# Branch products of a three-branch block as units of seven products of quarters

**Profile.** The page is one execution under the profiler, slowest core; times in us unless marked ns, Lnnn a source line. Parts: engine busy times, 40 slices in busy tenths (PEclk is TensorE's granted clock), DMA queues, the critical chain, the costliest instruction groups (busy, mean ns, idle before and its releaser), DMA issues.

```text
span 3303.0 us, 60784 instructions
## 1 busy us (share of the span) xinstructions
PE 3261.9 (99%) x25782; PEld 2995.1 (91%) x25782; DVE 1770.4 (54%) x3270; ACT 727.7 (22%) x1971; POOL 45.2 (1%) x83
## 2 busy tenths in 40 slices
PE   9999999999999999999999999999999999999999
PEld 7998889988999998888999997899879999988898
DVE  2545565414768651613455656666345566566652
ACT  1212211111011201011111225422131122253221
POOL 1000000000000000000000000000000000000000
PEclk9999999999999999999999999999999999999999
DMA  6453344453444303554444544333344545524432
GB/s 222 146 179 117 97 128 153 154 178 109 140 142 140 103 4 129 194 159 115 149 158 147 160 150 132 128 108 123 121 137 152 179 143 165 167 89 128 152 105 102
DMA packets 436203, 454.65 MB, mean 138 GB/s; under 512 B 25051, under 2 KB 412576, under 8 KB 435648
## 3 DMA queue, kind: packets, MB, share of 16 engines
q1 hardware_dynamic: 433344, 443.69, 42.3%
q0 software_dynamic: 2128, 5.19, 0.5%
q10 hardware_dynamic: 464, 1.90, 0.2%
HBM read 448.67 MB, written 2.10 MB: 136 GB/s over the span
## 4 chain that ended last, share of the span: by engine, by line
PE 96%; DVE 2%; ACT 1%; DVEq 1%; issue 0%; ACTq 0%; POOL 0%; POOLq 0%
PE bank L377 39%; PE bank L524 10%; PE bank L2247 9%; PE bank L315 5%; PE bank L558 5%; PE bank L2465 3%; PE bank L1872 3%; PE bank L1360 3%; PE bank L2357 1%; PE bank L2372 1%; PE bank L2393 1%; PE bank L2388 1%; PE bank L2382 1%; PE bank L2364 1%; PE bank L2376 1%; PE bank L2331 1%
## 5 line engine op out<-in xcount | busy, mean ns | idle before, releaser
L377 PE MATMUL bank<-xnT,ring 128*128 128x128 f32 (+1 forms) x4800 | 593.0, 280 | 2.2 <-ACT wk L1020 1.0
L377 PEld LDWEIGHTS bank<-xnT,ring 128*128 128x128 f32 x4800 | 575.9, 191 | 5.7 <-issue 4.4
L524 PE MATMUL bank<-xnT,ring 128*128 128x256 f32 x1536 | 343.0, 382 | 0.4 <-ACT G L430 0.4
L377 PE MATMUL bank<-hT,ring 128*128 128x128 f32 (+1 forms) x2816 | 339.0, 279 | 0.6 <-ACT G L405 0.5
L377 PEld LDWEIGHTS bank<-hT,ring 128*128 128x128 f32 x2816 | 330.2, 191 | 1.4 <-ACT G L405 1.4
L524 PEld LDWEIGHTS bank<-xnT,ring 128*128 128x128 f32 x1536 | 289.8, 191 | 40.3 <-ACT G L430 0.6
L2247 PE MATMUL bank<-xnT,ring 128*128 128x272 f32 (+1 forms) x1344 | 310.9, 390 | 0.0
L2247 PEld LDWEIGHTS bank<-xnT,ring 128*128 128x128 f32 x1344 | 252.6, 190 | 44.5
L442 DVE TENSOR_TENSOR ring<-ring 128x1024 f32<-128x1024 f32 x100 | 122.5, 1225 | 237.1 <-PE bank L377 194.0
L377 PE MATMUL bank<-G,ring 128*128 128x128 f32 (+1 forms) x1792 | 225.4, 279 | 0.0
L377 PEld LDWEIGHTS bank<-G,ring 128*128 128x128 f32 x1792 | 215.5, 191 | 0.0
(11 more groups left out here) (607 smaller groups left out, 4172.5 us busy)
## 6 DMA issues: line engine op xcount, KB each, us to landing
ring<-in_w_in SPq DMA_DIRECT2D x155, 2048.0 KB, 8.3
ring<-in_w_out SPq DMA_DIRECT2D x16, 3072.0 KB, 11.0
ring<-in_w_out SPq DMA_DIRECT2D x16, 2048.0 KB, 9.3
ring<-in_w_br SPq DMA_DIRECT2D x12, 2048.0 KB, 8.4
ring<-in_w_in SPq DMA_DIRECT2D x6, 512.0 KB, 8.0
G<-in_x POOLq DMA_DIRECT2D x2, 1024.0 KB, 8.9
wk<-in_pool_w POOLq DMA_DIRECT2D x2, 1024.0 KB, 9.2
out<-G SPq DMA_DIRECT2D x8, 256.0 KB, 2.3
```

Of the source, the lines that this page charges most:

```text
L377: mm = pe.matmul(out_, weights[:, k, :], x(k), start=(start and k == 0), stop=(k == HALF - 1), skip_group_check=True)
L524: mm = pe.matmul(bank[j][:, META:T], ring[:, s, k, j * P:(j + 1) * P], xnT[:, k, META:T], start=(k == 0), stop=(k == KT - 1))
```

**Timings so far.**

- timed runs, median (lowest to highest): 3311.01 us (3302.79 to 3314.41)
- profiled execution, span: 3303.0 us
- TensorE matmul busy: 3261.9 us, 99%
- VectorE busy: 1770.4 us, 54%
- ScalarE busy: 727.7 us, 22%
- DMA, mean: 138 GB/s
- mean granted TensorE clock: 0.996
- chain that ended last: TensorE: 96%
- of it, units (L377) / gates (L524) / branch products (L558): 39% / 10% / 5%

**Computes.**

```python
y_a = hgrn2_mixer(...)   # 272 x 1024 each: 16 meta tokens and 256 others
y_b = mlstm_mixer(...)
y_c = rwkv7_mixer(...)
merged = (jax.nn.sigmoid(g_a) * (y_a @ w_br[l, 0])     # w_br: 3 x 1024 x 2048
          + jax.nn.sigmoid(g_b) * (y_b @ w_br[l, 1])
          + jax.nn.sigmoid(g_c) * (y_c @ w_br[l, 2]))
h = h + merged @ w_out[l]
```

**Patch.** The branch products become units of seven products of quarters, eight units of 256 columns for each branch, with four matmuls of 128 tokens in each product. `turn_y_dve` makes the four combinations of y's quarters, `first_sums_dve` the weight sums of a branch's first unit, ahead of the last multiplication of y. The gates are evicted raw and ScalarE takes their sigmoid between the evictions of a unit. VectorE merges two tiles at a time from SBUF. The scratch of the units lies in `tok` and `wk`. `y_tile`, which counted the heads of y for TensorE, is gone, and the queue that loads the RWKV factors into `tok` waits for `merge_done` in place of `y_ready`.

```diff
...
+        def short_quarters(s, part):
+
+            w = wide[:, s]
+            low, high, c = w[:, 0:W8 // 2], w[:, W8 // 2:W8], BLK * part
+            return low[:, :, c:c + P], high[:, :, c:c + P], low[:, :, c + P:c + 2 * P], high[:, :, c + P:c + 2 * P]
+
+        def unit_pe(pe, s, lo, x12, x22, x21, x11, skip=0, short=None, part=0, turned=None):
 
             n = units["pe"].go() - 1
             t = tiles["pe"].go(1 + skip) - skip
             own = bank[(t - 1) % 2]
-            u = uses["pe"][s].go()
-            unit_slots.append((s, u))
-            a11, a12, a21_less, a22 = quarters(s)
-            s1, s2, s4 = sums
+            u = uses["pe"][s].go(0 if part else 1)
+            half = W8 // 2 if short else HALF
+            parts, unit_sums = (short_quarters(s, part), short.sums) if short else (quarters(s), sums)
+            rows = short.rows if short else t5_at
+            x0 = short.x0 if short else 0
+            b1, b2 = (short.first, short.second) if short else (xnT[:, 0:HALF], xnT[:, HALF:KT])
+            a11, a12, a21_less, a22 = parts
+            s1, s2, s4 = unit_sums
 
...
-                for k in range(HALF):
-                    mm = pe.matmul(out_, weights[:, k, :], x(k), start=(start and k == 0), stop=(k == HALF - 1),
+                for k in range(half):
+                    mm = pe.matmul(out_, weights[:, k, :], x(k), start=(start and k == 0), stop=(k == half - 1),
                                    skip_group_check=True)
                 return mm
 
             pe.wait_ge(w_loaded[s], 16 * u)
             pe.wait_ge(proj_free, t)
-            product(own[:, lo:MID], a11, lambda k: xnT[:, k, lo:MID], True).then_inc(S["st_full"], 1)
+            product(own[:, lo:MID], a11, lambda k: b1[:, k, lo:MID], True).then_inc(S["st_full"], 1)
             pe.wait_ge(work_free, work["pe"].go())
-            product(wbank(work["pe"].n)[:, lo:MID], a12, lambda k: xnT[:, HALF + k, lo:MID], True).then_inc(work_full, 1)
+            product(wbank(work["pe"].n)[:, lo:MID], a12, lambda k: b2[:, k, lo:MID], True).then_inc(work_full, 1)
+            if turned:
+                pe.wait_ge(S["st_turned"], turned)
             pe.wait_ge(S["st_act"], 4 * n + 1)
             pe.wait_ge(S["st_sum"], 4 * n + 2)
             product(own[:, META:MID], s2, lambda k: x22[:, k, :], False).then_inc(S["st_full"], 1)
             pe.wait_ge(work_free, work["pe"].go())
-            unit_banks.append(wbank(work["pe"].n))
-            corner = unit_banks[n][:, MID:T]
+            corner_bank = wbank(work["pe"].n)
+            made_units.append(Unit(s, u, parts, unit_sums, corner_bank, rows[n % 2]))
+            corner = corner_bank[:, MID:T]
             product(corner, s1, lambda k: x12[:, k, :], True).then_inc(S["st_full"], 1)
             pe.wait_ge(S["st_act"], 4 * n + 2)
             pe.wait_ge(S["st_sum"], 4 * n + 3)
-            product(own[:, lo:MID], a21_less, lambda k: x21[:, k, lo:MID], False).then_inc(S["st_full"], 1)
+            product(own[:, lo:MID], a21_less, lambda k: x21[:, k, lo - x0:MID - x0], False).then_inc(S["st_full"], 1)
             pe.wait_ge(S["st_act"], 4 * n + 3)
             pe.wait_ge(S["st_sum"], 4 * n + 4)
-            product(corner, s4, lambda k: xnT[:, HALF + k, MID:T], False).then_inc(work_full, 1)
+            product(corner, s4, lambda k: b2[:, k, MID:T], False).then_inc(work_full, 1)
             pe.wait_ge(S["st_act"], 4 * n + 4)
-            product(own[:, lo:MID], a22, lambda k: x11[:, k, lo:MID], False).then_inc(proj_full, 1 + skip)
+            product(own[:, lo:MID], a22, lambda k: x11[:, k, lo - x0:MID - x0], False).then_inc(proj_full, 1 + skip)
 
...
-                act.activation(hT[:, t % KT, META:T], bank[t % 2][:, META:T], ACT.Exp, scale=-1.0).then_inc(proj_free, 1)
+                act.activation(hT[:, t % KT, META:T], bank[t % 2][:, META:T], ACT.Copy).then_inc(proj_free, 1)
+
+        BR = D // BLK
+        br_sums = [tok[:, 512 * i:512 * (i + 1)].rearrange("p (k c) -> p k c", c=P) for i in range(3)]
+        br_part = [tok[:, 1808 + 512 * i:1808 + 512 * (i + 1)] for i in range(2)]
+        br_rows = [flat(wk)[:, 2048:2048 + P], tok[:, 2832:2832 + P]]
+        y_turned = [flat(wk)[:, 512 * i:512 * (i + 1)].rearrange("p (k t) -> p k t", t=P) for i in range(4)]
+        y_all = g[4]
+        branch = Short(br_sums, br_rows, META, y_all[:, 0:W8 // 2], y_all[:, W8 // 2:W8])
+
+        def part_rows(u):
+
+            at = 1808 + 512 * (u % 2) - META
+            return tok[:, at:at + T], tok[:, at + SEQ:at + SEQ + T]
 
         def merge_load(sp, b):
             wb = w_br[0, b].rearrange("(k p) n -> p k n", p=P)
+            units["sp"].go(BR)
             for s in range(SLOTS):
                 sp.wait_ge(*last_use[s])
                 sp.dma_start(wide[:, s], wb[:, :, 2 * BLK * s:2 * BLK * (s + 1)]).then_inc(w_loaded[s], 16)
-                last_use[s] = (br_full, KT * b + 4 * (s + 1))
-
-        def merge_pe(pe, b, y):
-            if b == 2:
-                pe.wait_ge(S["y_ready"], 3)
-            pe.wait_ge(turn_free, turns["pe"].n + 2)
-            for s in range(SLOTS):
-                pe.wait_ge(w_loaded[s], 16 * uses["pe"][s].go())
-                for j in range(4):
-                    pe.wait_ge(br_free, KT * b + 4 * s + j + 1)
-                    for k in range(W8):
-                        if b < 2 and s == j == 0:
-                            pe.wait_ge(S["y_tile"], W8 * b + k + 1)
-                        mm = pe.matmul(bank[6 + j % 2][:, META:T], wide[:, s, k, j * P:(j + 1) * P], y[:, k, META:T],
-                                       start=(k == 0), stop=(k == W8 - 1))
-                    mm.then_inc(br_full, 1)
+                last_use[s] = (proj_full, tiles["sp"].go(2))
+
+        def merge_pe(pe, b):
+            pe.wait_ge(S["y_ready"], b + 1)
+            for u in range(BR):
+                unit_pe(pe, u // 2, META, *y_turned, short=branch, part=u % 2,
+                        turned=None if u else count["pe"]["st_turned"].go())
+
+        def merge_act(act, b):
+            for u in range(BR):
+                d1, d2 = part_rows(u)
+                if u >= 2:
+                    act.wait_ge(S["part_used"], BR * b + u - 1)
+                unit_first_act(act, d1, META)
+                if u == 0:
+                    act.drain()
+                gate = hT[:, 2 * u:2 * u + 2, META:T]
+                act.activation(gate, gate, ACT.Sigmoid).then_inc(S["gate_out"], 1)
+                unit_second_act(act, d1)
+                unit_third_act(act)
+                unit_fourth_act(act, d2)
+                unit_last_act(act, d2, META)
+
+        def first_sums_dve(v):
+            n0 = units["dve"].now()
+            unit_sums12_dve(v, n0)
+            unit_sums34_dve(v, n0)
+
+        def turn_y_dve(v):
+            x12_, x22_, x21_, x11_ = y_turned
+            low, high = y_all[:, 0:W8 // 2], y_all[:, W8 // 2:W8]
+            v.tensor_tensor(x12_, low[:, :, MID:T], low[:, :, META:MID], ALU.subtract)
+            v.tensor_tensor(x21_, high[:, :, MID:T], low[:, :, MID:T], ALU.subtract)
+            v.drain()
+            v.tensor_tensor(x22_, high[:, :, MID:T], x12_, ALU.subtract)
+            v.drain()
+            v.tensor_tensor(x11_, high[:, :, META:MID], x22_, ALU.subtract)
+            v.drain()
+            v.nop().then_inc(S["st_turned"], 1)
 
         def merge_dve(v, b):
-            v.wait_ge(proj_free, tiles["dve"].go(KT) + 2)
-            with v.Fori(0, KT // 4) as i:
-                for j in range(4):
-                    gate, dst = hT[:, bass.ds(i * 4 + j, 1), META:T], merged[:, bass.ds(i * 4 + j, 1), META:T]
-                    v.tensor_scalar(gate, gate, 1.0, None, ALU.add)
+            tiles["dve"].go(KT)
+            turn_y_dve(v)
+            n0 = units["dve"].now()
+
+            def merge(u):
+                part = br_part[u % 2].rearrange("p (j t) -> p j t", t=SEQ)
+                gate, dst = hT[:, 2 * u:2 * u + 2, META:T], merged[:, 2 * u:2 * u + 2, META:T]
+                v.drain()
+                v.wait_ge(proj_free, tiles["dve"].now() + 2)
+                v.wait_ge(S["gate_out"], BR * b + u + 1)
+                if b == 0:
+                    v.tensor_tensor(dst, part, gate, ALU.mult).then_inc(S["part_used"], 1)
+                else:
+                    v.tensor_tensor(gate, part, gate, ALU.mult).then_inc(S["part_used"], 1)
                     v.drain()
-                    v.reciprocal(gate, gate)
-                    v.drain()
-                    v.wait_ge(br_full, i * 4 + (KT * b + j + 1))
-                    if b == 0:
-                        v.tensor_tensor(dst, bank[6 + j % 2][:, META:T].unsqueeze(1), gate, ALU.mult).then_inc(br_free, 1)
-                    else:
-                        v.tensor_tensor(gate, bank[6 + j % 2][:, META:T].unsqueeze(1), gate, ALU.mult).then_inc(br_free, 1)
-                        v.drain()
-                        v.tensor_tensor(dst, dst, gate, ALU.add)
```

(77 more changed lines are left out.)

**Estimate beforehand.** The prediction took TensorE to bound the stretch, with the three branch stages as unbroken products. Its terms, 7 + 1 + 10.5 - 13, gave about 5 us slower: 3316 us, between 3303 and 3327.

**Outcome.** Change in run time: +0.66%.

The changed kernel takes 3329.05 us (3327.18 to 3331.22) against 3306.90 us for the kernel before beside it: 22.2 us slower, a ratio of 1.0066 with a 95% interval of 1.0048 to 1.0083. The profiled executions differ as much: 3325.2 us against 3303.0 us, 22.2 us.

A forecast was written before the change was run, and what follows sets the result against it.

The forecast's parts named there:

- the low-rank piece now lands only after the merge: Before the RWKV low-rank products: TensorE waits for merge, two issues and the piece's landing, about 10.5 us.
- the third branch has filler enough: Start of the third stage: other TensorE work hides y's end and four combinations, which cost about 3.5 us in earlier branches.
- the sum: The forecast's total over the kernel: 7 + 1 + 10.5 - 13, about 5 us slower.
- the shorter products save 13 us, 9 to 16: Three branch stages: 224 products of 128x128 replace 128 of 128x256, 5.3 us less per stage at 0.223 us per matmul.
- a dearer switch between short products: Branch stages: with four matmuls per input instead of eight, switch cost may fall twice as often; a stage saves some 3 us.
- starting a stage costs 3.5 us in each of the first two branches: Before the first two stages: all of y must end, then four dependent operations run, two products hiding 1.8 us; 3.5 us each.
- The last merge was to add 1 us: Before the output projection: the last merge, on wider pieces, adds 1 us.
- The rival that the units of seven products cost more than plain products: Experiments' theory 2, branch stages: short units with sums, evictions and switches lose by themselves; no chance given.

The follow-up runs named there:

- the kernel before with the one wait: The kernel before, plain branch products, with the queue's one wait put from y_ready to merge_done of the second branch: 3315.30 us, ratio 1.0030.

**Why the prediction was wrong.**

The main cause of the 22 us: TensorE waits at two places where it did not wait before, each time in the end for a load of weights: 10.7 us ahead of the RWKV low-rank products and 6.4 us ahead of the third branch's products. Its granted clock falls after each wait. Two changes of order undo this: the loads of the RWKV factors, with the wait ahead of them, behind the first weights in the same queue, and the third branch's first weight sums behind y. With both, and all the arithmetic of the change kept, the kernel took 3302.71 us, against 3329.05 us for the change and 3307.35 us for the kernel before.

- The forecast was about 5 us slower, 3316 us from the 3311 known then, between 3303 and 3327, and slower by over 0.3% was given 0.30. The measured 3329.05 us lie outside. Some 17 us were not foreseen, and 13.0 went with one change, the third branch's first weight sums put behind y.
- Forecast: the low-rank piece now lands only after the merge, about 10.5 us of waiting. That was right. (Its parts, 2.4 for the merge, 1 for two issues and 6.8 for the landing, add up to 10.2; measured were 1.9, 1.2 and 7.6.) TensorE waited 10.7 us. With the factors' loads put later the wait was gone and the kernel took 3314.75 us. The queue issues in its program's order: a wait meant for two small loads of 256 KB held back the large ones behind it. This term left out the clock: the low-rank products took 9.03 us after the wait, 7.35 without it.
- Forecast: the third branch has filler enough, so its stage starts without a wait. This is the step that failed. It was read from the kernel before, where y's last multiplication on VectorE began at 1328.11 us, 15 us before the gate products, TensorE's filler, ended. But the change put the first weight sums ahead of that multiplication, and the sums need weights whose slot of the ring is freed only by late gate products (in the trace before, too, this load was issued only at 1329.54). In the first two branches the slot was loaded in time (VectorE went on at 392.11 and 806.40 us without a wait); in the third the gates use only two slots, and the load was issued at 1342.54. VectorE stood 21.41 us at the sums, y's multiplications began 19 us later than they did with the sums behind them (1353.71 and 1334.99 us), and TensorE waited 6.4 us for y. With the sums put behind y alone the kernel took 3316.08 us.
- The clock was no term of the sum. After the 6.4 us wait the third stage took 53.25 us, and 50.15 us where that wait was gone: 3.1 us. (With only the factors' loads moved the wait stayed, and the stage and the first output products behind it lost 1.5 + 1.7 us.) A later fall, near 1490 us, cost 3.3 us; it is in both traces that have this wait (6.4 and 6.3 us), and in none of the four that lack it. That the one leads to the other is likely, but not shown, since each kernel has one trace.
- On the clock, the Trainium skill, page "TensorE: Matmul & The Clock Gate", section "HAM oscillation — how this bites in real kernels", says that a wait for a load can put TensorE back to half clock, so that the products behind it start slow. This case's trace agrees: 0.76 of the clock in 875 to 880 us and 0.50 in 1362 to 1367 us, each right behind a wait.
- Forecast: the shorter products save 13 us, 9 to 16. The mechanism was right, and at the full clock the size too. The third stage without the wait took 50.15 us in place of 55.27, 0.224 us a matmul, with no sign of a dearer switch between short products. Three such stages would be 15.4 us. In the changed kernel they gave 3.8 + 3.2 + 2.0 = 9.0 us: each begins behind a wait, the first loses 0.9 us more to y's combinations, and the granted clock was 0.81 in 811 to 820 us, at the start of the second.
- Forecast: starting a stage costs 3.5 us in each of the first two branches. Measured: 2.4 us of waiting for y and 0.9 for its combinations in the first, 1.9 and 0.2 in the second; 5.4 us in place of 7. The last merge was to add 1 us: 1.9 us of waiting against 1.1.
- The rival that the units of seven products cost more than plain products is refuted: the kernel with both changes of order is 0.14% faster than the kernel before (interval 0.05% to 0.24%). About 3 us of the difference between the first two traces lie in the RWKV mixer and don't come from the change's waits: the trace with both changes of order, which has neither wait, has them too.

**What to carry to other kernels.**

When an operation is put ahead in an in-order stream, look at what it waits for, not only at what it takes: a sum of 0.7 us that needs a load stopped VectorE's stream for 21 us and put off work that was ready by 19. This holds for the queue that issues loads as much: put a wait on recycled scratch behind the loads that do not need that scratch. And price a wait of TensorE with the slow products behind it: here 10.7 us of waiting cost 12.4, and 6.4 us cost 9.5, or 12.8 if the fall near 1490 us belongs to it.

**What the runs showed of the hardware that was not expected.**

In the changed kernel the granted clock was 0.74 in 1490 to 1500 us (0.50 in 1489 to 1495), in the middle of the output product, with TensorE busy without a gap since 1417.89, for 70 us. Just before stood 16 short products, of 16 columns each, for the sums of squares (32 records, 4.14 us, 3.48 in the kernel before), and the 32 records of products behind them took 9.69 us instead of 7.00. The same fall is in the kernel with only the factors' loads moved (4.17 and 9.66 us), and in no other trace. What sets it off was not tried.

In the RWKV mixer the clock falls somewhere between 1210 and 1240 us in all six traces. Four neighbouring groups of products there take 13.1 us in the trace before (3.09 + 3.67 + 1.37 + 4.98) and 16.1 in the changed kernel (4.52 + 5.37 + 1.90 + 4.33), and 16.1 too in the other four, also in the kernel before with the one wait. Another fall lies in the hgrn2 mixer, ahead of all that was changed in that kernel: 0.66 in 365 to 375 us in the trace before and 1.00 in its own, whose first branch stage begins 4.1 us earlier. So 3 to 4 us of a difference between two traces can come from falls that have nothing to do with the change.
